# Three small moves in the order of steps of a hybrid attention and recurrence layer

## The diff under test

The step `x_sum` of the own block moves from behind the last value projection of the block before it to behind that block's first forget projection, and the first split moves with it; the splits come two and two in place of one, two and one. Behind the projection `ma1`, the transposes of the probabilities of chunk 0 come ahead of the scores of chunk 1. Behind `ma4`, the attention product of chunk 1 comes ahead of the recurrence's read-out of head 1.

```diff
@@ EXTRAS
-    "ma1": "scores1 probs_t0 update1",
+    "ma1": "probs_t0 scores1 update1",
     "bq2": "attend0 normalise1",
     "ma2": "scores2 keys2 chain3",
     "ma3": "probs_t1 normalise2",
-    "ma4": "read_out1 attend1 scores3",
+    "ma4": "attend1 read_out1 scores3",
     "ma5": "normalise3 probs_t2 keys3 kend_t2",
@@ steps() / prep(b)
         splits = [("x_split", b, q) for q in range(4)]
-        return ([[("x_square", b, 0)], [], [("x_sum", b, 0), splits[0]], splits[1:3], splits[3:]] if b == OWN
+        return ([[("x_square", b, 0)], [], [], [("x_sum", b, 0)] + splits[:2], splits[2:]] if b == OWN
                 else [splits[q:q + 1] + [("x_low", b, q - 1)] * (q > 0) for q in range(4)]
                 + [[("x_low", b, 3)]])
```

## What the kernel has to compute

```python
p = rms_norm(x, norm_g) @ w_in
aq, ak, av, ag, bq, bfg, bi, bg, ma, mb = split_projection(p)
f = lb + (1.0 - lb) * sigmoid(bfg)               # forget gate
# mixer A: chunks of 64 queries see a window of 128 keys
s = einsum(q, k) * ATTN_SCALE                     # "scores"
p = softmax(concatenate([s, sink]))[..., :-1]     # "normalise", "probs_t"
o = einsum(p, v)                                  # "attend"
# mixer B: per chunk
scores = where(causal, einsum(q_dec, k_inv), 0)   # "scores_b"
o = einsum(scores, v) + einsum(q_dec, S)          # "read_out"
S_new = exp(last) * S + einsum(k_end, v)          # "update"
# merge
ya = (attn_o * silu(ag)) @ w_ba
yb = (rms(rec_o) * silu(bg)) @ w_bb
y = rms_norm(x + (sigmoid(ma) * ya + sigmoid(mb) * yb) @ w_o)
```

## Baseline

| what | value |
|---|---|
| time, median of 3 runs | 419.34 us (418.89 to 419.62) |
| the profiled execution, its own time | 418.85 us |
| its span, slowest core (core 4) | 417.0 us |
| TensorE busy, share of the span | 406.9 us, 98% |
| VectorE busy | 258.3 us, 62% |
| ScalarE busy | 210.4 us, 50% |
| GpSimd busy | 141.8 us, 34% |
| chain that ended last, TensorE's share | 92% |
| span of cores 0, 1, 2, 3, 6, 7 | 397.2 to 398.3 us |
| span of cores 4, 5 | 417.0, 416.7 us |
| granted clock of TensorE, cores 4 and 5, first 150 us | 0.83 |
| the same, other cores | 1.00 |
| wait of TensorE at the own block's `x_sum`, cores 0, 6, 7 | 0.6, 1.2, 1.1 us |
| the same, cores 1 and 4 | none listed |

### Profiler output for the unedited kernel

The page is one execution under the profiler, slowest core; times in us unless marked ns, Lnnn a source line. Parts: engine busy times, 40 slices in busy tenths (PEclk is TensorE's granted clock), DMA queues, the critical chain, the costliest instruction groups (busy, mean ns, idle before and its releaser), DMA issues.

```text
span 417.0 us, 6917 instructions; the slowest of 8 cores (397.2 to 417.0 us)
## 1 busy us (share of the span) xinstructions
PE 406.9 (98%) x2619; PEld 381.8 (92%) x2619; DVE 258.3 (62%) x473; ACT 210.4 (50%) x365; POOL 141.8 (34%) x183
## 2 busy tenths in 40 slices
PE   8999999999999999999999999999999999999994
PEld 7699989998998898899899999999889999999993
DVE  4877975657164576779406977946771144688332
ACT  5849647444344673464214224556455464554651
POOL 2023006000000000001005850085485759899880
PEclk9888888888888888899999999999999999999998
DMA  8995353135113713601376423344333434455602
GB/s 205 335 306 171 68 138 88 20 75 125 35 20 77 181 41 57 182 2 39 73 158 201 131 81 102 116 151 128 137 113 106 149 116 154 152 193 164 192 8 105
DMA packets 55201, 51.04 MB, mean 122 GB/s; under 512 B 33152, under 2 KB 44672, under 8 KB 55168
## 3 DMA queue, kind: packets, MB, share of 16 engines
q1 hardware_dynamic: 50480, 44.03, 36.4%
q10 hardware_dynamic: 4688, 6.56, 6.0%
HBM read 45.05 MB, written 5.54 MB: 121 GB/s over the span
## 4 chain that ended last, share of the span: by engine, by line
PE 92%; DVE 3%; DMA 2%; ACT 1%; issue 1%; SPq 1%; DVEq 0%; ACTq 0%
PE bank L1248 80%; PE bank L1359 3%; DMA wi_raw<-in_w_i 2%; PE bank L1460 1%; PE bank L1323 1%; PE bank L1254 1%; PE bank L1431 1%; PE bank L1456 1%; PE bank L1445 1%; PE bank L1396 1%; PE bank L1271 1%; PE bank L1406 1%; PE bank L1415 0%; PE bank L1469 0%; PE bank L1422 0%
## 5 line engine op out<-in xcount | busy, mean ns | idle before, releaser
L644 POOL TENSOR_TENSOR w_lo<-w_raw,w_hi 128x256 fp32r<-128x256 f32 x164 | 131.3, 834 | 110.5 <-ACT w_hi L735 110.4
L1248 PE MATMUL bank<-x_hi,w_hi 128*128 128x264 f32 (+1 forms) x272 | 79.9, 294 | 0.0
L1248 PE MATMUL bank<-x_lo,w_hi 128*128 128x264 f32 (+1 forms) x272 | 77.6, 285 | 0.0
L1248 PE MATMUL bank<-x_hi,w_lo 128*128 128x264 f32 (+1 forms) x272 | 77.5, 285 | 0.0
L1248 PE MATMUL bank<-x_hi,wf_hi 128*128 128x384 f32 (+2 forms) x192 | 67.0, 349 | 0.0
L1248 PE MATMUL bank<-x_lo,wf_hi 128*128 128x384 f32 (+2 forms) x192 | 65.6, 342 | 0.0
L1248 PE MATMUL bank<-x_hi,wf_lo 128*128 128x384 f32 (+2 forms) x192 | 65.6, 342 | 0.0
L735 ACT ACTIVATE w_hi<-w_raw 128x1024 fp32r<-128x1024 f32 x50 | 52.5, 1051 | 7.8 <-PE bank L1248 7.8
L1248 PE MATMUL bank<-wi_hi,x_hi 128*128 128x512 f32 x128 | 52.1, 428 | 0.7 <-DVE wi_hi L1000 0.7
L1248 PEld LDWEIGHTS bank<-x_hi,w_hi 128*128 128x128 f32 x272 | 51.0, 188 | 1.0 <-issue 0.2
L1248 PE MATMUL bank<-wi_lo,x_hi 128*128 128x512 f32 x128 | 51.6, 425 | 0.1
(11 more groups left out here) (213 smaller groups left out, 751.9 us busy)
## 6 DMA issues: line engine op xcount, KB each, us to landing
w_raw<-in_w SPq DMA_DIRECT2D x50, 512.0 KB, 4.0
x_raw<-in_x_t ACTq DMA_DIRECT2D x12, 384.0 KB, 4.8
kend_rows<-kend_sq SPq DMA_DIRECT2D x64, 48.0 KB, 2.1
kend_tok<-kend_rows SPq DMA_DIRECT2D x16, 192.0 KB, 2.7
x_raw<-in_x_t SPq DMA_DIRECT2D x7, 384.0 KB, 16.2
wf_raw<-in_w_f SPq DMA_DIRECT2D x4, 512.0 KB, 13.9
wi_raw<-in_w_i SPq DMA_DIRECT2D x3, 512.0 KB, 10.3
res<-in_x_t SPq DMA_DIRECT2D x4, 264.0 KB, 5.4
```

Of the source, the lines that this page charges most:

```text
L644: ins = pool.tensor_tensor(w_lo[i][:, k], w_raw[i][:, k], w_hi[i][:, k].bitcast(F32), ALU.subtract)
L1248: ins = pe.matmul(out, *pairs[n], start=first and n == 0, stop=last and n == 2)
```

## Timing with the edit

| | before | after |
|---|---|---|
| time, median | 419.30 us (418.86 to 419.98, 10 runs) | 420.48 us (401.80 to 421.83, 8 runs) |
| span of the profiled execution | 417.0 us (core 4) | 420.0 us (core 3) |
| time of the profiled execution | 418.85 us | 421.83 us |

The account below looks back on a forecast made before the run. TensorE was taken to bound the kernel, busy 98% of the span. On core 4, 0.8 us gained less 0.4 us lost made it 0.4 us faster: likeliest 418.9 us, range 417.9 to 419.8.

Parts of the forecast that it names:

- two attention moves: Attention stage on core 4: both TensorE stops go, a late copy costs some 0.25 us; net gain 0.8 us.
- move of the sum of squares: Own block's normalisation: takes no wait on core 4, starts the root's reciprocal some 7 us later; costs about 0.4 us.
- The two stops in the attention: TensorE waits for copies of transposed probabilities (0.57 us) and of an attention output (0.51 us); both were to go.
- A new stop of 0.25 us at the product of chunk 2: Attention: TensorE runs about 1.1 us ahead, chunk 3's softmax only about half; this product finds its copy late.
- The splits end near 199.4 us and the value projection stops for about 0.4 us: Own block: last split ends there instead of 194.2, while the value projection starts near 195.5, wanting a quarter every 1.4 us.
- The two extra table loads of ScalarE: Own block's normalisation: ScalarE's sigmoid comes ahead, with a return to the root's table and back, 1.28 us each.
- a new stop of about 0.4 us: Own block's value projection on core 4 waits for late splits; taken off the 0.8 us gain.
- The way to the slower side: Gates, tables and splits 1.5 us later than reckoned, value projection stops at each quarter: 420.2 us; slower given 0.12.
- That cores waiting 0.6 to 1.2 us at the sum would gain: At the sum of squares' matmuls on cores other than core 4: moving the sum is a gain there.

## Review

### Why the prediction was wrong

The forecast was 418.9 us, 0.4 us faster, by two attention moves that gain 0.8 us and a move of the sum of squares that costs 0.4 us. The kernel takes 420.48 us in the median against 419.30 us, 1.2 us slower than before, and 2.2 us slower (421.52 us) where like is set against like.

**The main cause of the outcome** is a chain that the move of the sum starts and that the forecast didn't follow past VectorE. The gates of heads 1 to 3 stand behind the own block's splits on VectorE. With the sum behind the first forget projection the last split ends 5.5 us later (199.66 for 194.17 us), and so these gates come later. SyncE, the queue that issues the transfers, takes the keys of each head through DRAM as stores, a wait and a load, in order, 3.9 to 4.6 us a head. It ran 4.1 us late at the end of that, where the residual and then the rope tables are loaded. The tables landed 4.8 us later (first rotation at 226.53 instead of 221.69 us on the slowest core), and TensorE stood for 1.2 us at `q_dec`, the queries that VectorE makes behind the rotations, and 0.5 us at `raw`, a bank that ScalarE then frees. With the tables issued ahead of the residual in the otherwise full change, they landed in time and these stops were gone on all eight cores, and the kernel took 400.66 us (one execution) where the full change takes 401.80 to 402.76 us and before 400.68 and 400.82 us (each with every core's TensorE clock at 0.99 or more). With the tables issued later still it took 403.70 us (one execution), with a stop of 1.5 to 2.3 us for the rotated keys on all cores.

**A second part of the stop at `q_dec`** is that VectorE was slower on the way to it. Five of its instructions took 4.15 and 4.28 us on the two cores that stopped 1.2 us, beside GpSimd's subtractions, where the kernel before had 2.3 to 2.7 us. The same changed kernel on another chip, with the tables as late, had 1.99 to 2.40 us for them on all cores and no stop. There TensorE's clock was lower too, 0.89 on core 0 between 200 and 240 us. But core 0 of the changed kernel's profile, at full clock, reached the stop 34.4 us behind the start of the half-filled last tile of the value projection, and with VectorE that quick `q_dec` would have been ready after 33.3 us: by this estimate the late tables alone would not have caused this stop.

**The two stops in the attention** (0.57 and 0.51 us to go): right. Both went on every core, with the full change and with the attention moves alone.

**A new stop of 0.25 us at the product of chunk 2**: right, 0.29 us. A further 0.2 us at the scores of the recurrence, behind the state update, wasn't seen ahead; it came with the attention moves alone too and not with the move of the sum alone. So the attention part gains 0.6 us and not 0.8 us.

**The splits end near 199.4 us and the value projection stops for about 0.4 us**: right in kind, somewhat large in size; they ended at 199.66 us and the stop was 0.25 us on core 3 and came on every core. The two extra table loads of ScalarE came as forecast, 1.28 us each. The Trainium skill, "ScalarE: Activation LUTs", section "What ACT_TABLE_LOAD costs", gives about 1283 ns for the load and 1380 ns more for a drain; the load agrees, but here ScalarE's instruction before the load ends at 184.28, the load runs from 184.29, and the square root begins at 185.59, so the measured switch is 1.3 us.

**The step that failed** is "a new stop of about 0.4 us", taken as the whole price of the sum's move. It is one of four: 0.3 us at the low parts, 0.2 to 1.2 us for the keys' way through DRAM (`kend_tok`), and up to 1.2 and 0.5 us at `q_dec` and `raw`, 3.0 us together on core 3, the slowest of the changed kernel's profile. With the move of the sum alone, on another chip, the first came on all eight cores and the second on seven (0.3 to 2.4 us), the last two on none. The gates were moved in the reckoning on VectorE, but the transfers that wait for them, and the ones that only stand behind those, were not.

**The way to the slower side** that the forecast named, with 420.2 us, was the value projection stopping at each quarter. The time is near that, the mechanism is not: the value projection stopped once, for 0.25 us, so that the number came near is luck.

**That cores waiting 0.6 to 1.2 us at the sum would gain**: the wait did go on them, but it didn't set the time. In 68 spans of the changed kernel at a mean clock of 0.99 or more the median was 398.5 us against 398.1 us before.

What stays open: the change costs 1 to 2 us on the chip of the result, and on another the full change measured the same as before (ratio 0.9988, 0.9972 to 1.0004). On that one, and with the move of the sum alone on a third, the stops at `q_dec` and `raw` didn't come; TensorE's clock averaged 0.87 to 0.93 between 200 and 240 us on most cores there. No run set the clock or moved GpSimd's subtractions alone, so what each of them has in the difference between the chips is read from profiles side by side. Of the 3.0 us between the slowest spans of the two profiles 0.6 us is not assigned, and the 1.5 us between the full change and the variant with early tables rests on executions from different sessions, few of each.

### What to carry to other kernels

When a step is moved, follow it to every queue that waits for it, the one that issues the transfers above all, and then to what stands behind it in that queue and has nothing to do with it. This in-order queue of store, wait and load gave back 1.2 us of 5.3 us: what needs nothing from the moved step and is wanted early (here the tables) belongs ahead of what is wanted late (here the residual). A gain read from one wait, 0.5 us or less, is smaller than a delay of 4 us in a queue whose slack wasn't looked up.

### What the runs showed of the hardware

The same VectorE instruction took longer beside GpSimd's subtractions of 128x256 tiles. The scan that makes `prod` took 0.82 us on core 4 before, where GpSimd was idle for nearly all of it, and on core 3 after, where eight subtractions ran from 237.22 to 244.29 us, 1.37 us; its neighbours went from 0.33 to 0.77 us and from 0.16 to 0.71 us, though the next scan took 0.81 us beside them as well. The changed kernel on the second chip, core 0, had 0.33 and 0.17 us for the neighbours and 0.82 us for the scan, and there GpSimd was idle from 216.15 us until the scan was half done, at 218.82.

```profile
240.42 1.37 DVE L1121 TENSOR_TENSOR_SCAN prod<-f_own,start_f 128x320 f32<-128x320 f32 x1
...
242.27 0.81 DVE L1123 TENSOR_TENSOR_SCAN rev<-f_own,end_one 128x320 f32<-128x320 f32 x1
```

From the first rotation to `q_dec` VectorE needed 16.6 us on core 3 after and 15.2 us on core 4 before. The Trainium skill, "GPSIMD Engine Reference", section "1. Specifications", says that the engine's SBUF interfaces are shared with VectorE's instructions of two SBUF inputs or in a two-port mode; the first scan agrees, the second doesn't show it.

The full change had its lowered clock in different places on two chips: in the result's profile four cores had 0.81 to 0.87 in the first 165 us and 1.00 from 200 us on; on the second chip most cores had 0.90 to 0.94 in the first 80 us, 1.00 from 80 to 165 us, and 0.88 to 0.93 from 200 to 240 us, all of these between its levels of 1.2 and 2.4 GHz. A stop of 1 us in one stretch was there on one chip and not on the other.
